# Order of the opening loads, parameter rows and first row statistics in a two-block fp32 forward pass

### What does this kernel compute?

```python
def rmsnorm(x, g):
    xf = x.astype(jnp.float32)
    y = xf * lax.rsqrt(jnp.mean(xf * xf, axis=-1, keepdims=True) + RMS_EPS)
    return (y * g.astype(jnp.float32)).astype(x.dtype)

def even_mixer(h, w_in, conv_w, pool_w, pool_scale, w_out):
    z = h @ w_in                       # (256 x 1024) @ (1024 x 2048)
    gate_b, gate_c = z[..., :A_W], z[..., A_W:2 * A_W]
    val, pool_in = z[..., 2 * A_W:3 * A_W], z[..., 3 * A_W:]
    y_a = gate_b * causal_dwconv(gate_c * val, conv_w)
    y_b = multiscale_pool(pool_in, pool_w, pool_scale)
    return jnp.concatenate([y_a, y_b], axis=-1) @ w_out

def first_block(x, mix_norm_g, ...):
    h = x
    for layer in range(DEPTH):
        hn = rmsnorm(h, mix_norm_g[layer])
        h = h + (even_mixer(hn, ...) if layer % 2 == 0 else odd_mixer(hn, ...))
        h = h + conv_ffn(rmsnorm(h, ffn_norm_g[layer]), ...)
    return rmsnorm(h, final_norm_g)
```

### Which lines change?

SP now issues x0, the first two halves of T0, x1, the two halves of T1 (each half a transfer with its own semaphore), T2, T3, then the later parameter rows and the constants, and then T4 and what follows. ACT's queue carries only the sixteen rows of `mix_norm_g` and the identity, in this order. POOL issues no parameter rows.

The root mean square of x0 comes from VectorE: two `bn_stats`, one `bn_aggr`, mean times mean plus EPS, plus the variance; POOL then does the power alone. ACT squares x1 only, and does so behind the second group of gains of x0. A one-element Square at the start of ACT loads its table.

TensorE transposes sixteen columns first, does eight identity products in place of eleven, then the transposes of x0, then six identity products in place of seven. The transposes of x1 move from block k = 2 to block k = 6 of the head. All three row tiles are transposed after tile m = 2 of the projection, and DVE copies their 359 columns behind the splits of T2 and T3. GpSimd's first four loads of the side weights wait until T1's `w_lo` is done. In the convolution two semaphores become one.

The core of the diff:

```diff
+        first_rows, later_rows = row_pieces[:1], row_pieces[1:]
+        N_FIRST = first_rows[0][2]
...
-            for m, full in enumerate((part_raw, raw_full[T_EV % SLOTS])):
-                dst = raw[T_EV % SLOTS][:, 1024 * m:1024 * m + 1024].rearrange("p (k n) -> p k n", k=2)
-                sp.dma_start(dst, kview(ev_w)[:, 2 * m:2 * m + 2, 1536:2048]).then_inc(full, 16)
-            for t in range(T_EV + 1, T_FFN0):
+            load_x(0)
+            load_part(T_EV, 0)
+            load_part(T_EV, 1)
+            load_x(1)
+            for m in range(2):
+                load_part(T_EV + 1, m)
+            for t in range(T_EV + 2, T_EV + 4):
+                load(t)
+            for r, p, m, src in later_rows:
+                sp.dma_start(stage[p:p + m, r, :], src).then_inc(in_later, 16)
+            sp.dma_start(cst[:, P:], I["consts"][:, P:C_ALL]).then_inc(in_later, 16)
+            for t in range(T_EV + 4, T_FFN0):
                 load(t)
...
-            act.dma_start(ident, I["consts"][:, 0:P]).then_inc(in_id, 16)
             for r, p, m, src in first_rows:
                 act.dma_start(stage[p:p + m, r, :], src).then_inc(in_rows, 16)
-            act.dma_start(cst[:, P:], I["consts"][:, P:C_ALL]).then_inc(in_cst, 16)
+            act.dma_start(ident, I["consts"][:, 0:P]).then_inc(in_id, 16)
...
-            half_squares("ev", 0)
-            half_squares("ev", 1)
+            act.wait_ge(half_ready, 1)
+            nc.scalar.activation(rs[:, 39:40], half[:, 0:1], ACT.Square)
             for i in range(4):
+                if i == 2:
+                    half_squares("ev", 1)
                 split_part(T_EV + i // 2, i % 2)
...
             dve.wait_ge(in_h[0], 16)
+            for c in range(2):
+                last = nc.vector.bn_stats(st[:, 40 + 6 * c:46 + 6 * c], h[:, 0, 512 * c:512 * c + 512])
+            chain(last)
+            chain(nc.vector.bn_aggr(st[:, 4:6], st[:, 40:52]))
+            chain(nc.vector.tensor_scalar(rs[:, 0:1], st[:, 4:5], st[:, 4:5], EPS, ALU.mult, ALU.add))
+            nc.vector.tensor_tensor(rs[:, 0:1], rs[:, 0:1], st[:, 5:6], ALU.add).then_inc(first_stats, 1)
+            dve.wait_ge(vec_ps, 1)
+            nc.vector.tensor_copy(vec[:, 0:N_FIRST], ps[4][:, 0:N_FIRST]).then_inc(vec_ready, 1)
             half_scale("ev", 0)
-            dve.wait_ge(vec_ps, 1)
-            nc.vector.tensor_copy(vec[:, 0:P], ps[4][:, 0:P]).then_inc(vec_ready, 1)
...
             split(T_EV + 3)
+            dve.wait_ge(vec_ps, 2)
+            nc.vector.tensor_copy(vec[:, N_FIRST:N_ROWS], ps[4][:, N_FIRST:N_ROWS]).then_inc(vec_ready, 1)
...
-                            if tt == 0 and k == (2 if name == "ev" else 6):
+                            if tt == 0 and k == 6:
                                 transposes(name, 1)
-                            if name == "ev" and tt == 1 and k == 0:
-                                later_vec_rows()
...
             pe.wait_ge(in_id, 16)
-            for _ in range(11):
+            pe.wait_ge(in_rows, 16)
+            nc.tensor.transpose(ps[4][:, 0:N_FIRST], stage[0:N_FIRST, 0, :], ident[0:N_FIRST, 0:N_FIRST]).then_inc(vec_ps, 1)
+            for _ in range(8):
                 nc.tensor.matmul(ps[7][:, 0:P], ident, ident, start=True, stop=True)
-            pe.wait_ge(in_rows, 16 * len(first_rows))
-            vec_rows(0).then_inc(vec_ps, 1)
             transposes("ev", 0)
-            for _ in range(7):
+            for _ in range(6):
                 nc.tensor.matmul(ps[7][:, 0:P], ident, ident, start=True, stop=True)
...
                 f_tile(T_EV + m, (m - 2) % 4, mid=(lambda: head_out("ev")) if m == 2 else None)
+                if m == 2:
+                    later_vec_rows()
...
-            for r, p, m, src in later_rows:
-                pool.dma_start(stage[p:p + m, r, :], src).then_inc(in_later, 16)
             nc.gpsimd.memset(half[:, :], -0.5).then_inc(half_ready, 1)
             pool.wait_ge(half_ready, 1)
-            row_rstd("ev")
+            pool.wait_ge(first_stats, 1)
+            nc.gpsimd.tensor_tensor(rstd[:, 0:1], rs[:, 0:1], half[:, 0:1], ALU.pow).then_inc(rstd_ready, 1)
+            row_rstd("ev", 1)
...
+            pool.wait_ge(lo_done, T_EV + 2)
             for s in range(SLOTS):
                 side_load(U_FFN0 + s, ada_view(0, s % 2, s // 2))
```

More of the change, by code:

```diff
@@ L353, in build @@
         in_h = [sem(f"in_h{t}") for t in range(TT)]
[L354 to L357, removed]
+        part_raw, part_hi, part_lo = [sem(f"part_raw{i}") for i in range(2)], sem("part_hi"), sem("part_lo")
+        first_rows, later_rows = row_pieces[:1], row_pieces[1:]
+        N_FIRST = first_rows[0][2]
+        in_id, in_rows = sem("in_id"), sem("in_rows")
         in_later, in_small = sem("in_later"), sem("in_small")
+        first_stats = sem("first_stats")
         vec_ps, vec_ready, cs_ready = sem("vec_ps"), sem("vec_ready"), sem("cs_ready")
@@ L485, in _, with load_x, load_part @@
             x_v = I["x"][0].rearrange("(t p) d -> p t d", p=P)
-            for t in range(TT):
+            def load_x(t):
                 sp.dma_start(h[:, t, :], x_v[:, t, :]).then_inc(in_h[t], 16)
+            def load_part(t, m):
+                full = raw_full[t % SLOTS] if m else part_raw[t - T_EV]
+                dst = raw[t % SLOTS][:, 1024 * m:1024 * m + 1024].rearrange("p (k n) -> p k n", k=2)
+                k = 4 * (t - T_EV) + 2 * m
+                sp.dma_start(dst, kview(ev_w)[:, k:k + 2, 1536:2048]).then_inc(full, 16)
             def load(t):
@@ L603, in half_squares @@
                     nc.scalar.activation(hs[:, t, 512 * c:512 * c + 512], h[:, t, 512 * c:512 * c + 512], ACT.Square,
-                                         scale=1.0 / 32.0, accum_out=st[:, 2 * t + c:2 * t + c + 1]).then_inc(sq_done, 1)
+                                         scale=1.0 / 32.0, accum_out=st[:, 2 * t + c:2 * t + c + 1]).then_inc(sq_done, 2 if name == "ev" else 1)
             def gain_op(dst, src, gain, shift, b):
@@ L663, in split_part @@
             def split_part(t, m):
-                if (t, m) == (T_EV, 0):
-                    act.wait_ge(part_raw, 16)
+                if m == 0:
+                    act.wait_ge(part_raw[t - T_EV], 16)
                 else:
@@ L1280, in _ @@
             take("ev", 1)
-            dve.wait_ge(vec_ps, 2)
-            nc.vector.tensor_copy(vec[:, P:N_ROWS], ps[4][:, P:N_ROWS]).then_inc(vec_ready, 1)
             nc.vector.memset(ev_cv[:, :, 0:2], 0.0)
@@ L1315, in _ @@
                 dve.wait_ge(EV["tap2"], 2 * m + 2)
-                for tap, done in ((1, EV["tap1"]), (0, EV["conv"])):
+                for tap in (1, 0):
                     for b in range(2):
@@ L1319, in _ @@
                         nc.vector.scalar_tensor_tensor(av, ev_cv[:, b, tap:tap + S], col("ev_conv_w", 4 * tap + 2 * m + b),
-                                                       av, ALU.mult, ALU.add).then_inc(done, 1)
-                    dve.wait_ge(done, 2 * m + 2)
+                                                       av, ALU.mult, ALU.add).then_inc(EV["conv"], 1)
+                    dve.wait_ge(EV["conv"], 4 * m + 4 - 2 * tap)
                 split(t + 5)
@@ L2093, in _ @@
             pe.wait_ge(in_id, 16)
-            for _ in range(11):
+            pe.wait_ge(in_rows, 16)
+            nc.tensor.transpose(ps[4][:, 0:N_FIRST], stage[0:N_FIRST, 0, :], ident[0:N_FIRST, 0:N_FIRST]).then_inc(vec_ps, 1)
+            for _ in range(8):
                 nc.tensor.matmul(ps[7][:, 0:P], ident, ident, start=True, stop=True)
-            pe.wait_ge(in_rows, 16 * len(first_rows))
-            vec_rows(0).then_inc(vec_ps, 1)
             transposes("ev", 0)
-            for _ in range(7):
+            for _ in range(6):
                 nc.tensor.matmul(ps[7][:, 0:P], ident, ident, start=True, stop=True)
             def later_vec_rows():
-                pe.wait_ge(in_cst, 16)
-                pe.wait_ge(in_later, 16 * len(later_rows))
-                for r in range(1, ROW_TILES):
+                pe.wait_ge(in_later, 16 * (len(later_rows) + 1))
+                pe.wait_ge(vec_ready, 1)
+                for r in range(ROW_TILES):
                     last = vec_rows(r)
@@ L2631, in row_rstd @@
                     else:
-                        pool.wait_ge(sq_done, sq_count(name, t, 0))
+                        pool.wait_ge(sq_done, 2 if name == "ev" else sq_count(name, t, 0))
                         chain(nc.gpsimd.tensor_scalar(rs[:, c:c + 1], st[:, 2 * t:2 * t + 1], 1.0, EPS, ALU.mult, ALU.add))
```

2 lines of the change are left out of this document (1 added, 1 removed).

### What does the profiler show before the change?

One profiled execution on the slowest core, in us unless ns is written; L12 is line 12 of the kernel. 1 busy time (PEld: TensorE's weight loads), 2 busy tenths in 40 slices (PEclk: granted clock), 3 DMA queues, 4 the chain that ended last, 5 costly groups with the idle time before them and its releaser, 6 DMA issues.

```text
span 1240.0 us, 18559 instructions
## 1 busy us (share of the span) xinstructions
PE 1226.5 (99%) x7013; PEld 1063.4 (86%) x7013; DVE 967.7 (78%) x1218; ACT 703.3 (57%) x1061; POOL 135.4 (11%) x249
## 2 busy tenths in 40 slices
PE   8999999999999999999999999999999999999998
PEld 7989888888778989998889888888888998888887
DVE  5867999977885798898788688997685898676654
ACT  6555555556465555555677566555564243755552
POOL 5000000010000211111133201120010010000000
PEclk9999999999999999999999999999999999999999
DMA  9746777665562798893132448997456587386540
GB/s 325 236 153 219 241 248 239 223 198 182 184 204 68 236 331 309 314 334 115 55 122 69 137 170 291 392 391 262 170 200 208 171 309 267 123 292 211 179 160 34
DMA packets 153649, 265.77 MB, mean 214 GB/s; under 512 B 6092, under 2 KB 110480, under 8 KB 153584
## 3 DMA queue, kind: packets, MB, share of 16 engines
q1 hardware_dynamic: 134560, 204.75, 48.8%
q0 software_dynamic: 18544, 59.65, 13.7%
q10 hardware_dynamic: 480, 0.49, 0.1%
HBM read 263.78 MB, written 1.08 MB: 214 GB/s over the span
## 4 chain that ended last, share of the span: by engine, by line
PE 87%; DVE 8%; ACT 2%; issue 2%; POOL 1%; DMA 0%; POOLq 0%; ACTq 0%; DVEq 0%
PE ps L1948 24%; PE ps L1928 17%; PE ps L1931 9%; PE ps L1914 4%; PE ps L1913 4%; PE ps L1912 4%; DVE w_lo L1141 2%; PE ps L1991 2%; PE ps L1992 2%; PE ps L1993 2%; PE ps L2055 2%; PE ps L1969 2%; PE ps L1971 2%; PE ps L1970 2%; PE ps L2057 2%
## 5 line engine op out<-in xcount | busy, mean ns | idle before, releaser
L1141 DVE TENSOR_TENSOR w_lo<-raw,w_hi 128x2048 fp32r<-128x2048 f32 (+3 forms) x211 | 434.1, 2071 | 32.2 <-ACT w_hi L580 31.9
L580 ACT ACTIVATE w_hi<-raw 128x2048 fp32r<-128x2048 f32 (+3 forms) x213 | 368.7, 1737 | 61.6 <-PE ps L1948 51.1
L1928 PE MATMUL ps<-xn,w_hi 128*128 128x512 f32 x976 | 244.9, 393 | 0.1
L1928 PEld LDWEIGHTS ps<-xn,w_hi 128*128 128x128 f32 x976 | 178.3, 189 | 35.3 <-issue 1.6
L1931 PEld LDWEIGHTS ps<-xn,w_lo 128*128 128x128 f32 x976 | 133.1, 190 | 9.6
L1931 PE MATMUL ps<-xn,w_lo 128*128 128x256 f32 x976 | 136.1, 283 | 0.0
L1948 PE MATMUL ps<-w_hi,a_hi 128*128 128x512 f32 x432 | 134.7, 393 | 0.2 <-DVE a_lo L1853 0.2
L661 ACT ACTIVATE work<-ps 128x512 f32<-128x512 f32 x61 | 36.3, 594 | 171.7 <-PE ps L1931 171.7
L1948 PE MATMUL ps<-w_lo,a_hi 128*128 128x512 f32 x432 | 133.6, 390 | 0.0
L1948 PE MATMUL ps<-w_hi,a_lo 128*128 128x512 f32 x432 | 133.3, 390 | 0.0
L1912 PE MATMUL ps<-xn,w_hi 128*128 128x256 f32 x432 | 122.8, 284 | 0.0
(11 more groups left out here) (362 smaller groups left out, 2007.7 us busy)
## 6 DMA issues: line engine op xcount, KB each, us to landing
raw<-in_ffn_w SPq DMA_DIRECT2D x64, 1024.0 KB, 5.6
side<-in_ada_w POOLq DMA_DIRECT2D x96, 512.0 KB, 6.1
raw<-in_ffn_w_in SPq DMA_DIRECT2D x40, 1024.0 KB, 5.2
raw<-in_ffn_w_out SPq DMA_DIRECT2D x32, 512.0 KB, 5.2
raw<-in_gm_w_in SPq DMA_DIRECT2D x16, 1024.0 KB, 6.5
raw<-in_od_w_in SPq DMA_DIRECT2D x12, 1024.0 KB, 5.4
raw<-in_gm_w_out SPq DMA_DIRECT2D x8, 1024.0 KB, 5.7
raw<-in_ev_w_in SPq DMA_DIRECT2D x7, 1024.0 KB, 12.4
```

Of the source, the lines that this page charges most:

```text
L580: nc.scalar.activation(w_hi[s][:, 0:w], raw[s][:, 0:w], ACT.Copy).then_inc(hi_done, 1)
L1141: nc.vector.tensor_tensor(w_lo[s][:, 0:w], raw[s][:, 0:w], w_hi[s][:, 0:w].bitcast(F32), ALU.subtract)\
L1928: nc.tensor.matmul(o, hi, xn[:, 512 * k:512 * k + 512], start=k == 0, stop=False)
```

### How long did it take before?

| | value |
|---|---|
| median of three runs | 1241.67 us |
| span of the profiled execution | 1240.0 us |
| TensorE busy | 1226.5 us (99%) |
| TensorE weight loads busy | 1063.4 us (86%) |
| VectorE busy | 967.7 us (78%) |
| ScalarE busy | 703.3 us (57%) |
| GpSimd busy | 135.4 us (11%) |
| memory traffic | 265.77 MB, mean 214 GB/s |

### What was predicted before the run?

TensorE, dense from its first product, bounds the kernel, so only the head's end counts. Block 6 0.70 us later, CAST 0.39 and one transpose 0.10 make +1.2 us: 1242.8 us, range 1240.8 to 1244.5.

### What happened to the run time?

New time over old: 1.0019, so close to no change.

The changed kernel takes 1244.16 us (median of 19 runs, 1243.81 to 1244.35); the kernel before, run beside it on the same chip, takes 1241.79 (median of 19 runs, one of which took 2468.22). The ratio is 1.0019 with a 95% interval from 1.0013 to 1.0025: 2.4 us slower, 0.2%. The forecast was 1242.8 us with a range from 1240.8 to 1244.5. The sign is right and the time lies inside the range, but the loss is twice the +1.2 us of the sum. The profiled span grows from 1240.0 to 1242.4 us, and TensorE's busy time stays: 1226.0 us after, 1226.5 before.

What follows compares the result with a forecast made beforehand.

Steps and rivals of the forecast that it cites:

- the sum: Whole kernel: block 6 0.70 us later, a stretched CAST 0.39, one more transpose 0.10, together +1.2 us.
- the start of the chain: Opening: identity lands at 5.58 us, fewer passes follow, x0's transposes start at 9.42 us, 0.94 us earlier.
- full blocking: Rival, head: VectorE's CASTs and POOL's scales block each other fully, +3.2 us, 1244.9 us; chance 0.08.
- T4 late: Rival, behind m = 2: late rows or ScalarE's line behind Silu stall TensorE; with 1.5 us, 1244.2 us; chance 0.07.
- Squares of x1: ScalarE, behind the second pair of gains: two squares take 1.23 us, leaving 0.12 us of the gain at T1.
- x1's transposes behind the last quarter: TensorE's head: eight transposes, 0.82 us, now follow the wait for x0's last quarter; block 6 starts 0.70 us later.
- VectorE beside POOL: Head: POOL's scales stretch one VectorE CAST by 0.39 us, on the chain to block 6; bounds 0 to 0.78.
- Statistics of x0, rows, Silu: Opening: x0's statistics hidden; behind m = 2: one more row transpose, 0.10 us; ScalarE's Silu wait costs nothing.
- The opening kept: Rival, head: x1 squared without holding T1 back, head ends 0.94 us earlier less 0.10, 1240.8 us; chance 0.20.
- The clock: Rival, TensorE's opening: faster pace comes later, blocks 0 to 3 slower, at most 0.3 us; chance within others' 0.02.

Runs made afterwards that it cites:

- three steps undone: Changed kernel with the identity issued first, x1's squares behind the split of T0's first half, and x1's transposes back at block 2: 1241.84 us.
- early squares: Changed kernel with x1's squares directly behind the split of T0's first half: 1243.08 us; with x1's transposes also back at block 2: 1242.49 us.
- the late squares: Kernel before with x1's squares behind the second gains of x0 and x1's transposes at block 6, nothing else changed: 1243.65 us.
- four products: Changed kernel with four unused identity products ahead of x0's transposes in place of eight: 1242.65 us.

### Why was the prediction right and where it was wrong?

- **The step that failed: the start of the chain.** The prediction put the identity at 5.58 us, "the upper 6.0", and x0's transposes at 9.42. Measured are 6.58 and 10.38, beyond that upper bound. The passes between them were priced rightly (3.80 us against 3.84). What failed is that only the later issue was counted, and the time from issue to landing was kept at 4.3 us. With the slower pace of the transposes the first gains are 1.09 us later than priced, and T1's split 1.07 (14.73 against 13.66). That is nearly the whole difference between +1.2 and +2.4; to the rest go VectorE (0.19 us above its price), POOL (0.11) and T4 (0.1 to 0.2), less the rows: 0.25 us behind m = 2 and as much less in the head, nothing in place of the 0.10. Moving the identity in either kernel shows the term: 0.9 us back in the changed one, landing at 6.51 in the one before. The trace of before did hold a warning: the same load list has small loads, issued later on other queues, with 5.3 to 5.9 us to landing (kilobytes and median us):

```profile
work<-in_ffn_conv_w POOLq DMA_DIRECT2D x1, 26.0 KB, 5.3
...
work<-in_c POOLq DMA_DIRECT2D x1, 4.0 KB, 5.9
```

- **The range: partly luck.** The sum's own bounds ended at +2.4, 1244.0 us (the terms as written add to +2.5). The range reached 1244.5 because it took in a part of the two slow rivals, full blocking and T4 late, and the runs refute both as causes. The time lies inside it for another reason.
- **Squares of x1: right.** Priced 1.23 us, measured 1.23, at the place named.
- **x1's transposes behind the last quarter: right.** From the end of that quarter to block 6 the prediction had 0.94 us, measured are 1.05 (20.08 to 21.13); the 0.11 more is the wait of 0.16 for POOL's second scale, whose cover was called thin.
- **VectorE beside POOL: the size nearly right, the instruction wrong.** Priced was one CAST at 0.39 us; measured are two subtractions at 0.29 each, 0.58. The CASTs were not touched (0.28 each). The Trainium skill, "SBUF — State Buffer", section "Who interferes with whom", also says that a VectorE instruction with two inputs in SBUF contends with a GpSimd instruction that reads SBUF. The trace agrees with it: the subtraction has two such inputs. Full blocking of the one that comes second, which the prediction takes from the same section, is seen for POOL and not for VectorE. POOL's two scales took 1.29 us longer than in the kernel before, and the last section shows that they stood still behind VectorE's low parts; only 0.16 us of that reached TensorE. VectorE did not stand still: a subtraction lost 0.29 us inside scales of over 2 us, and the low parts, also with two inputs, lost nothing (1.23 and 1.21 us; the one at 13.14 us, ahead of the scales, took 1.23). The rival of full blocking, with 2.0 us more on the chain, falls by this.
- **Statistics of x0, rows, Silu: right.** Hidden, as priced; T4 late by 0.1 to 0.2 us, and not by the 1.5 of the rival. With three steps undone nothing of it is left to see in the time.
- **The opening kept: no.** The reason given against it held: the squares stand behind the gains and not in ScalarE's wait for TensorE, which grew to 3.69 us.
- **The clock: as said.** The slower pace lasted to about 12 us; blocks 0 to 3 waited anyway.

### What carries over to other kernels?

A small load that starts the critical chain goes first on its queue: one place down it cost 0.4 us of issue and 0.9 us of flight here, and the flight has to be read from loads issued at the later moment, not from its own. Work is free only in front of an engine's wait; moved behind it, it is paid in full, on ScalarE (1.23 us of squares) as on TensorE (0.8 us of transposes by the profiles, 0.6 by the medians). Before VectorE's and POOL's work is moved to overlap, look which of VectorE's instructions have two SBUF inputs: POOL waited for their end, and VectorE lost a few tenths, now on a subtraction and now on a CAST.

### What did the runs show of the hardware that was not expected?

The moment at which TensorE's pace rises differs between executions with the same opening. Up to x0's transposes the two kernels with early squares have the same instructions and times, and yet the eight take 1.05 us in the one and 1.91 in the other (TensorE's timelines, first the one without, then the one with the transposes at block 2); the granted clock reads 1.00 (2.4 GHz) from 10 to 12 us in both.

```profile
10.35 1.05 PE L2042 MATMUL ps<-cst,work 128*128 128x128 f32 x8
```

```profile
10.38 1.91 PE L2042 MATMUL ps<-cst,work 128*128 128x128 f32 x8
```

The second: a scale of POOL that starts while VectorE runs an instruction with two SBUF inputs stands still until that instruction ends. Undisturbed, a scale of 128 x 512 takes 1.55 to 1.57 us, as the profile of the run with the identity second in the kernel before shows. VectorE is idle there when each scale starts, and a low part that starts within the second one does not lengthen it (VectorE's copy, then POOL's scales, from their timelines):

```profile
11.81 0.29 DVE L1277 COPY vec<-ps 128x128 f32<-128x128 f32 x1 [2.36 <-PE ps L2092]
```

```profile
10.03 1.57 POOL L2674 TENSOR_SCALAR work<-h,rstd 128x512 f32<-128x512 f32 x1 [0.17 <-POOL rstd L2637]
...
11.59 1.55 POOL L2674 TENSOR_SCALAR work<-h,rstd 128x512 f32<-128x512 f32 x1
```

In the changed kernel VectorE's low parts run to 17.05 and 19.13 us, and POOL's timeline shows the two scales ending at 18.61 and 20.68, each 1.55 to 1.56 us behind:

```profile
15.98 2.63 POOL L2695 TENSOR_SCALAR work<-h,rstd 128x512 f32<-128x512 f32 x1 [0.17 <-issue]
...
18.60 2.08 POOL L2695 TENSOR_SCALAR work<-h,rstd 128x512 f32<-128x512 f32 x1
```

The same sum comes out in the kernels with one step moved (the late squares, the identity first, four products). The second scale of the kernel before fits less well: 1.86 us, where the sum gives 2.01. Why VectorE, where it comes second, loses only some tenths of a us, and which of its instructions loses them, stays open.
